# All 31 convolution taps on VectorE, with the unit order and the fill table of both mixers rewritten

## What was changed

The eight GpSimd taps, their two buffers and the semaphore go. VectorE runs all 31 taps and then only signals. As it takes one tile after every fourth tap (k = 2, 6, 10, ...), up to eight tiles are now split before the convolution ends. `ORDER`, `FILL` and `PRODUCT_AT` are rewritten; in layer 0 all eight tiles that TensorE has before the convolution's end stand ahead of the matmul of branch D (`d_pd` 8, `c_conv` 0), in layer 1 seven of them behind it (`d_pd` 1, `c_conv` 7).

```diff
@@ -37,7 +37,6 @@
 BQL, BKVL = 256, 128
 CCH, TAPS = 256, 31
 PAD = TAPS // 2
-POOL_TAPS = 8
 WINDOWS = (2, 4, 8, 16)
 DG, DCH = 64, 256
 FFN, NE, ED = 2816, 8, 3584
@@ -63,7 +62,7 @@
 N_OUT = 4
 
 
-ORDER = ('D C B c0 m4 c1 Q m5 K V *c d0 m6 d1 m7 b0 *d b1 m8 *b a0 m9 a1 m11 n2 n0 m10 n1 n3 *a', 'B C D c0 V K c1 Q *c m4 d0 m5 d1 b0 *d m6 b1 m7 *b a0 a1 m9 m10 m8 m11 *a')
+ORDER = ('D C B c0 m4 c1 Q m5 K V *c d0 m6 d1 m7 b0 *d b1 m8 *b a0 m9 a1 n2 n0 m11 m10 n1 n3 *a', 'B C D V c1 c0 K Q *c d0 m5 d1 m4 *d b0 m6 b1 m7 *b a0 a1 m9 m10 m8 m11 *a')
 
 
 def mixer_units(l):
@@ -206,40 +205,40 @@
 
 
 FILL = {
-    "c_in": (4, 5),
-    "c_glu": (1, 1),
-    "d_pd": (5, 5),
-    "c_conv": (3, 3),
-    "c_ln": (2, 1),
-    "c_op": (0, 0),
+    "c_in": (4, 4),
+    "c_glu": (1, 2),
+    "d_pd": (8, 1),
+    "c_conv": (0, 7),
+    "c_ln": (1, 1),
+    "c_op": (1, 0),
     "b_z0": (2, 1),
     "b_zT0": (1, 0),
-    "b_up0": (2, 1),
+    "b_up0": (2, 0),
     "b_T0": (0, 1),
     "b_sm0": (1, 1),
-    "b_pT0": (1, 1),
-    "b_o0": (2, 1),
-    "b_z1": (1, 3),
-    "b_zT1": (3, 1),
-    "b_up1": (0, 1),
-    "b_T1": (0, 0),
-    "b_sm1": (1, 2),
-    "b_pT1": (2, 1),
+    "b_pT0": (1, 0),
+    "b_o0": (2, 2),
+    "b_z1": (1, 1),
+    "b_zT1": (3, 0),
+    "b_up1": (0, 3),
+    "b_T1": (1, 1),
+    "b_sm1": (1, 1),
+    "b_pT1": (1, 2),
     "b_o1": (0, 0),
     "a_n0": (0, 0),
     "a_T0": (0, 0),
     "a_sm0": (2, 2),
-    "a_wT0": (1, 0),
-    "a_o0": (2, 1),
-    "a_n1": (7, 5),
+    "a_wT0": (2, 0),
+    "a_o0": (1, 1),
+    "a_n1": (6, 5),
     "a_T1": (1, 0),
-    "a_sm1": (2, 2),
-    "a_wT1": (0, 0),
-    "a_o1": (2, 1),
+    "a_sm1": (1, 2),
+    "a_wT1": (1, 0),
+    "a_o1": (3, 1),
 }
 
 
-PRODUCT_AT = [{"b_T0": 2, "b_up1": 3, "a_n0": 1}, {"b_up0": 2, "b_up1": 3, "a_n0": 1}]
+PRODUCT_AT = [{"b_T0": 2, "b_up1": 3, "a_n0": 1}, {"b_up0": 2, "b_zT1": 3, "a_n0": 1}]
 BR_LO = {3: 2, 2: 4, 1: 6, 0: 8}
 
 
@@ -368,8 +367,6 @@
         kpe_c = place("kpe_c", [P, BROPE])
         glu_p = place("glu_p", [P, 2, G, P + 2 * PAD], at=q_at)
         conv = place("conv", [P, 2, G, P], at=q_at + 4 * 2 * G * (P + 2 * PAD))
-        conv_p = place("conv_p", [P, 2, G, P], at=q_at + 4 * 2 * G * (2 * P + 2 * PAD))
-        tap = place("tap", [P, G, P], at=q_at + 4 * 2 * G * (3 * P + 2 * PAD))
         lnz = place("lnz", [P, G, CCH], at=q_at + 8192)
         pdT = place("pdT", [P, G, 2, P], at=kc_at)
         hdT = place("hdT", [P, 2, G, P], at=kc_at + 2048)
@@ -463,7 +460,7 @@
             "b_zsq b_zrstd b_z b_zT b_zT_sb b_up b_heads b_kpe b_sq b_nst b_rstd b_qk b_T b_T_sb b_scores b_nmx "
             "b_exp b_rinv b_pT b_pT_sb b_o b_o_sb b_oT "
 
-            "c_th c_glu c_T c_T_sb c_taps c_conv c_back c_mv c_rstd c_z c_zth c_act c_zT glu_zero "
+            "c_th c_glu c_T c_T_sb c_conv c_back c_mv c_rstd c_z c_zth c_act c_zT glu_zero "
             "d_pd d_pd_sb d_hd d_hd_sb "
 
             "br_hi br_lo br_used a_gated mg_ready mg_T gb_psum gb_sb x_ready "
@@ -668,19 +665,6 @@
                     load_layer(0)
                     load_b_weights(0)
 
-                pool.wait_ge(S["c_T_sb"], 2 * (l + 1))
-                for c in range(2):
-                    for k in range(TAPS - POOL_TAPS, TAPS):
-                        w = colp[:, l, 20 + 2 * k + c:21 + 2 * k + c]
-                        if k == TAPS - POOL_TAPS:
-                            chain(pool.tensor_scalar(conv_p[:, c, :, :], glu_p[:, c, :, k:k + P], w, None, ALU.mult))
-                            continue
-                        chain(pool.tensor_scalar(tap[:], glu_p[:, c, :, k:k + P], w, None, ALU.mult))
-                        ins = pool.tensor_tensor(conv_p[:, c, :, :], conv_p[:, c, :, :], tap[:], ALU.add)
-                        if c and k == TAPS - 1:
-                            ins.then_inc(S["c_taps"], 1)
-                        else:
-                            chain(ins)
                 pool.wait_ge(S["c_mv"], l + 1)
                 for g in range(G):
                     ins = power(rln[:, g:g + 1], mv[:, 2 * g + 1:2 * g + 2], 1, 1.0)
@@ -1404,7 +1388,7 @@
                 for c in range(2):
                     chain(dve.tensor_scalar(conv[:, c, :, :], glu_p[:, c, :, 0:P], colp[:, l, 20 + c:21 + c],
                                             colp[:, l, 16 + c:17 + c], ALU.mult, ALU.add), back=c)
-                for k in range(1, TAPS - POOL_TAPS):
+                for k in range(1, TAPS):
                     for c in range(2):
                         w = colp[:, l, 20 + 2 * k + c:21 + 2 * k + c]
                         chain(dve.scalar_tensor_tensor(conv[:, c, :, :], glu_p[:, c, :, k:k + P], w, conv[:, c, :, :],
@@ -1414,9 +1398,8 @@
                         run(tiles[:1])
                         tiles = tiles[1:]
 
-                dve.wait_ge(S["c_taps"], l + 1)
                 dve.wait_ge(S["dve_order"], order[0])
-                dve.tensor_tensor(conv[:], conv[:], conv_p[:], ALU.add).then_inc(S["c_conv"], 1)
+                dve.sem_inc(S["c_conv"], 1)
                 run(tiles)
 
                 for g in range(G):
```

## What the kernel has to compute

```python
glu = c_in[..., :C_CH] * jax.nn.sigmoid(c_in[..., C_CH:])            # C_CH = 256
conv = lax.conv_general_dilated(
    glu, lp['c_dw'][:, None, :], window_strides=(1,),                # 31 taps, depthwise
    padding=[(C_CONV_WIDTH // 2, C_CONV_WIDTH // 2)],
    dimension_numbers=('NWC', 'WIO', 'NWC'), feature_group_count=C_CH) + lp['c_dw_b']
out_c = jax.nn.silu(layer_norm(conv, lp['c_ln_g'], lp['c_ln_b'])) @ lp['c_w_o']
...
mod = (jax.nn.silu(cvec) @ lp['ada_w'] + lp['ada_b'])                # the adaLN units m, n
a_q, a_k, a_v, b_q, b_kv, b_kpe, c_in, d_in, gate_logits = split_columns(m @ lp['w_in'], IN_SPLIT)
...
merged = (gates[..., 0, :] * out_a + gates[..., 1, :] * out_b
          + gates[..., 2, :] * out_c + gates[..., 3, :] * out_d)
```

## The kernel as it stood

| | |
|---|---|
| median of three runs | 1895.06 us |
| profiled execution | 1899.18 us, span 1897.4 us |
| TensorE busy | 1771.2 us (93%) |
| VectorE busy | 1345.4 us (71%) |
| ScalarE busy | 1099.9 us (58%) |
| GpSimd busy | 224.4 us (12%) |
| mixer of layer 0, mixer of layer 1 | about 45 to 358 us, 563 to 880 us |
| chain that ended last: TensorE, VectorE, DMA | 75%, 9%, 5% |

### Its profile

How to read it: one execution, slowest core, us unless ns; L and a number is a source line. 1 busy time by engine, 2 the same in 40 slices (tenths; PEclk the granted TensorE clock), 3 DMA queues, 4 the chain that set the end, 5 groups by cost and what they waited for, 6 DMA issues and landing times.

```text
span 1897.4 us, 22144 instructions
## 1 busy us (share of the span) xinstructions
PE 1771.2 (93%) x8214; PEld 1393.7 (73%) x8214; DVE 1345.4 (71%) x1032; ACT 1099.9 (58%) x1026; POOL 224.4 (12%) x242
## 2 busy tenths in 40 slices
PE   5989997899989898788999999999999999999978
PEld 2867764678878666556878887887878888778856
DVE  1774555545457645554788888888888888888897
ACT  2535434544344344333777777777787777777754
POOL 2430112300004401001200000000000000000180
PEclk8999997999999999978999999999999999999999
DMA  9655677795546465632999999999999999999995
GB/s 329 221 201 203 215 262 243 228 334 191 178 125 205 151 222 200 222 115 101 356 364 366 382 361 380 370 365 384 361 377 373 365 386 357 378 370 368 381 332 198
DMA packets 234951, 546.43 MB, mean 288 GB/s; under 512 B 9668, under 2 KB 16312, under 8 KB 234896
## 3 DMA queue, kind: packets, MB, share of 16 engines
q1 hardware_dynamic: 227552, 523.09, 77.4%
q0 software_dynamic: 6992, 22.45, 3.5%
q10 hardware_dynamic: 352, 0.15, 0.0%
HBM read 537.10 MB, written 21.14 MB: 294 GB/s over the span
## 4 chain that ended last, share of the span: by engine, by line
PE 75%; DVE 9%; DMA 5%; ACT 5%; issue 4%; POOL 1%; SPq 0%; ACTq 0%; DVEq 0%
PE B L1771 19%; PE B L1773 18%; PE B L1772 18%; PE X L1771 4%; PE X L1773 4%; PE X L1772 4%; DVE lo L1251 3%; DVE conv L1410 2%; DMA raw<-in_moe_w 2%; ACT hi L830 2%; PE B L1835 2%; DMA raw<-in_ffn_w 1%; PE X L2184 1%; DMA raw<-in_w_in 1%; DMA raw<-in_ada_w 1%
## 5 line engine op out<-in xcount | busy, mean ns | idle before, releaser
L1251 DVE TENSOR_TENSOR lo<-raw,hi 128x2048 fp32r<-128x2048 f32 (+2 forms) x443 | 1015.4, 2307 | 225.2 <-ACT hi L830 221.1
L830 ACT CAST hi<-raw 128x2048 fp32r<-128x2048 f32 (+2 forms) x443 | 841.2, 1903 | 426.8 <-PE B L1773 304.5
L1771 PE MATMUL B<-hi,xg_hi 128*128 128x512 f32 x896 | 361.8, 404 | 16.1 <-DVE lo L1251 8.6
L1772 PE MATMUL B<-lo,xg_hi 128*128 128x512 f32 x896 | 350.9, 392 | 0.0
L1773 PE MATMUL B<-hi,xg_lo 128*128 128x512 f32 x896 | 350.8, 392 | 0.0
L1771 PE MATMUL B<-hi,hT_hi 128*128 128x512 f32 (+2 forms) x704 | 276.7, 393 | 16.3 <-DVE lo L1251 9.5
L1772 PE MATMUL B<-lo,hT_hi 128*128 128x512 f32 (+2 forms) x704 | 270.5, 384 | 0.0
L1773 PE MATMUL B<-hi,hT_lo 128*128 128x512 f32 (+2 forms) x704 | 270.3, 384 | 0.0
L1771 PEld LDWEIGHTS B<-hi,xg_hi 128*128 128x128 f32 x896 | 168.9, 188 | 71.8 <-DVE lo L1251 28.9
L1773 PEld LDWEIGHTS B<-hi,xg_lo 128*128 128x128 f32 x896 | 168.8, 188 | 36.9
L1772 PEld LDWEIGHTS B<-lo,xg_hi 128*128 128x128 f32 x896 | 169.3, 189 | 32.2
(11 more groups left out here) (330 smaller groups left out, 1578.0 us busy)
## 6 DMA issues: line engine op xcount, KB each, us to landing
raw<-in_moe_w SPq DMA_DIRECT2D x336, 1024.0 KB, 5.4
raw<-in_ada_w SPq DMA_DIRECT2D x48, 1024.0 KB, 6.0
raw<-in_w_in SPq DMA_DIRECT2D x48, 1024.0 KB, 5.1
raw<-in_ffn_w SPq DMA_DIRECT2D x33, 1024.0 KB, 5.1
raw<-in_w_out SPq DMA_DIRECT2D x8, 1024.0 KB, 4.9
xrows<-in_tables POOLq DMA_DIRECT2D x12, 512.0 KB, 11.2
yrows<-in_tables POOLq DMA_DIRECT2D x12, 512.0 KB, 28.6
raw<-in_a_w_o SPq DMA_DIRECT2D x4, 1024.0 KB, 12.4
```

The lines of the kernel that those rows point to most:

```text
L830: act.copy(hi[:, h, 0:n], raw[:, s, 0:n]).then_inc(S["hi_ready"], 1)
L1251: dve.tensor_tensor(lo[:, s, 0:n], raw[:, s, 0:n], hi[:, h, 0:n].bitcast(F32), ALU.subtract).then_inc(S["lo_ready"], 1)
L1771: pe.matmul(out, s_hi, w_hi, start=start, stop=False)
L1772: pe.matmul(out, s_hi, w_lo, start=False, stop=False)
```

## Forecast, written ahead of the run

VectorE was taken to set the pace in the Conformer branch, with TensorE nearly filled too. The terms summed to between 7 us gained and 4 us lost, likeliest 3 us gained: 1892 us, range 1878 to 1908.

## On the chip

Change in run time: -0.65%.

The changed kernel takes 1881.46 us (median of 9 runs, 1875.32 to 1887.37) against 1894.04 us (9 runs, 1887.26 to 1899.73, the three of the page before among them) for the kernel before: a ratio of 0.9935 with a 95% interval of 0.9917 to 0.9953, so 12.3 us (1894.04 x 0.0065) less. The profiled execution took 1877.91 us, with a span of 1876.1 us.

The account below looks back on a forecast made before the run.

Parts of the forecast that it names:

- That VectorE sets the pace in the Conformer branch, and feeds TensorE its tiles: Conformer branch of each mixer: VectorE busy 49.77 of 57 us and 54.11 of 58, its queue also giving TensorE weight halves.
- That GpSimd, and not the chain of dependent taps, makes a tap cost 0.65 us: Convolution taps: VectorE and GpSimd hinder each other, so a tap costs 0.58 to 0.65 us beside GpSimd.
- The chain: Rival for the taps: 0.65 us is their chain's latency; 60 take 39 us, 10 us more per layer, time 1915 us.
- The price of a tap without GpSimd: VectorE's convolution: 60 taps at 0.47 to 0.50 us take 28 to 30 us, likeliest 1 us longer per layer.
- What the waits are worth: First layer: part of TensorE's 6.8 us of waits for splits can go, as splits follow every eight quicker taps.
- That the convolution would end some us later and TensorE wait there: Convolution's end: some us later, as the last tiles are split before it; TensorE may wait there instead.
- That the shifted fills could win or lose a few us each: Placement: the other shifted fills can win or lose a few us each.
- That the expert stage is not touched: Expert stage, more than half of the time: the change does not touch it.

## Looking back

### Why the forecast held in its direction, and missed in its size

The forecast was 1892 us, 1878 to 1908, against 1881.46 measured. The time lies in the range, but the gain was put at 3 us and is 12.3; a gain of over 0.5%, which came, had a chance of only 0.30, less than the 0.42 for a time within 0.5%. The sum behind the forecast ran from 7 us gained to 4 us lost, and 12.3 lie outside it. That the wider range took the time in is luck: no term of the sum reached so far.

**The main cause of the gain.** GpSimd's eight taps slowed the 23 that VectorE made beside them and so held back the splits that stand between the taps; TensorE waited for its tiles and then ran at a lower clock. With the taps moved to VectorE alone, under the old order, the kernel took 1886.30 us, 7.8 us of the 12.3 (ratio 0.9959, 0.9936 to 0.9982). The stages show 8.8 us for it: 4.6 in layer 1's convolution stage (51.2 to 46.6 us from first to first transpose, with 2.7 us of TensorE's waits for split tiles gone), 0.8 and 3.4 in layer 0's convolution and the norm behind it. More than the bare waits comes back, because the clock fell behind them. Before, in layer 1, TensorE waited 1.9 us from 627.2 us on, and in the two stretches behind it the view of the engines by stretch (length, busy us of TensorE, its weight loads, VectorE, ScalarE and GpSimd, the granted clock, DMA share, GB/s) was

```profile
628.00:633.00 5.00, 3.89 (x12) 3.12 (x13) 5.00 (x10) 2.11 (x2) 2.50 (x2) 0.74 0.65 210
633.00:638.00 5.00, 5.00 (x22) 4.05 (x21) 4.86 (x3) 1.44 (x1) 0.00 (x0) 0.92 0.12 11
```

0.74 and 0.92 of full speed (2.4 GHz), so partly at the lower level of 1.2 GHz: from 630.3 to 633.7 us matmuls start 0.43 us apart instead of 0.23. Without that wait the clock is 1.00 in the whole stage: in the kernel after, with the taps alone, and with all taps on VectorE and the new order in one of the two layers. With the new order alone, GpSimd's taps kept, the wait is there and the clock 0.97, as before. In the norm stage of layer 0 the clock rose from 0.92 to 1.00.

**That VectorE sets the pace in the Conformer branch, and feeds TensorE its tiles: right.** One round is eight tap instructions and one split tile. In layer 1 of the kernel before it took 7.5 us, from one split to the next (start, duration):

```profile
604.08 2.28 DVE L1251 TENSOR_TENSOR lo<-raw,hi 128x2048 fp32r<-128x2048 f32 x1
606.28 5.37 DVE L1410 SCALAR_TENSOR_TENSOR conv<-glu_p,colp,conv 128x256 f32<-128x256 f32 x8
611.58 2.28 DVE L1251 TENSOR_TENSOR lo<-raw,hi 128x2048 fp32r<-128x2048 f32 x1
```

In the kernel after it takes 5.4 us:

```profile
601.64 2.28 DVE L1235 TENSOR_TENSOR lo<-raw,hi 128x2048 fp32r<-128x2048 f32 x1
603.84 3.25 DVE L1394 SCALAR_TENSOR_TENSOR conv<-glu_p,colp,conv 128x256 f32<-128x256 f32 x8
607.01 2.28 DVE L1235 TENSOR_TENSOR lo<-raw,hi 128x2048 fp32r<-128x2048 f32 x1
```

TensorE makes 24 matmuls, 0.227 us from start to start, for such a tile, which is also 5.4 us. Of a tile's two halves only `lo` comes from VectorE, and that is the one for which TensorE waited. VectorE was slower than its consumer and now keeps up with it.

**That GpSimd, and not the chain of dependent taps, makes a tap cost 0.65 us: right.** The chain was the rival that would have made the kernel slower (1915 us), and the trace after rules it out: with the chain unchanged and GpSimd silent a tap comes every 0.40 us. With GpSimd's eight taps put back beside an otherwise unchanged VectorE, sixteen take 10.43 us instead of 6.43 and the kernel 1900.17 us instead of 1881.46.

**The price of a tap without GpSimd: the term that failed.** I priced 60 taps at 0.47 to 0.50 us each, 28 to 30 us, and so expected VectorE's work on the convolution to last about 1 us longer in each layer. They take 24.3 us in layer 0, against 27.8 us for 44 and the add, and 24.4 against 27.5 in layer 1. The 0.50 came from a group of eight (628.89 to 632.85 us) in which GpSimd was still working up to 630.6, and the 0.47 is the length of one record, which overlaps the next; the distance between starts, 0.40, was what counted. So this work became 3.5 and 3.1 us shorter instead of 1 us longer.

**What the waits are worth: the other term that was too small.** I had counted TensorE's waits for splits in layer 0, 6.8 us, of which a part "can go". With the taps moved alone they fell to 2.7 us, in the change to 2.1. The 2.7 us of such waits in layer 1 and the clock were not in the sum at all.

**That the convolution would end some us later and TensorE wait there: the first half wrong, the second right in layer 0 and small.** Counted from the start of the stage, the convolution ends at 39.6 us instead of 40.2 in layer 0 and at 44.7 instead of 45.1 in layer 1. TensorE waits 1.85 us for it in layer 0 (nothing before), since it no longer waits for the splits ahead of it (2.3 us before) and comes there earlier; this is more than paid for behind it. In layer 1 there is no such wait.

**That the shifted fills could win or lose a few us each: too vague, and it hid the second cause.** The new tables alone, with GpSimd's taps kept, gave 1890.88 us, 4.3 us less (0.9956 to 0.9998). It lies mostly in branch B of layer 1, which took 102.3 us before and 96.9 with the new tables alone. With all taps on VectorE and the new tables in that layer only it took 96.8 us: TensorE's gaps fell from 9.3 to 6.4 us in sum, and its busy time from 93.1 to 90.3 us, at a clock of 1.00 instead of 0.97. That could not be summed without following each tile to its step, but I should have priced the gaps of that stage instead of setting them to nothing. What the new tables of layer 0 are worth stays open. That the expert stage is not touched was right: 1018 to 1021 us in all seven traces.

### What to carry to other kernels

Before giving part of a VectorE loop to GpSimd, price the loop with GpSimd beside it: here VectorE spent 27.8 us on 44 tap instructions and the final add beside GpSimd, and 24.3 us on 60 without it. Read an instruction's price in a dense queue from start to start in a stretch where the neighbour is silent, not from a record's length or a mixed group. And where two engines run in step, compare one round of the feeder with one round of the consumer; here a feeder that was 2.1 us slower in each round left its consumer waiting 2.7 us, and cost it another 1.9 us at a lower clock.

### What the hardware showed

VectorE's taps and GpSimd's instructions slow each other in the trace, in a fixed pattern. VectorE's timeline of the kernel before, one period of three taps:

```profile
82.12 0.95 DVE L1410 SCALAR_TENSOR_TENSOR conv<-glu_p,colp,conv 128x256 f32<-128x256 f32 x1
...
83.00 0.69 DVE L1410 SCALAR_TENSOR_TENSOR conv<-glu_p,colp,conv 128x256 f32<-128x256 f32 x1
...
83.62 0.47 DVE L1410 SCALAR_TENSOR_TENSOR conv<-glu_p,colp,conv 128x256 f32<-128x256 f32 x1
```

GpSimd's timeline in the same kernel:

```profile
76.45 2.55 POOL L679 TENSOR_TENSOR conv_p<-conv_p,tap 128x256 f32<-128x256 f32 x1
...
82.06 0.73 POOL L679 TENSOR_TENSOR conv_p<-conv_p,tap 128x256 f32<-128x256 f32 x1
82.89 0.98 POOL L678 TENSOR_SCALAR tap<-glu_p,colp 128x256 f32<-128x256 f32 x1
83.95 0.74 POOL L679 TENSOR_TENSOR conv_p<-conv_p,tap 128x256 f32<-128x256 f32 x1
```

GpSimd's pair of instructions repeats every 1.9 us, and three taps fit into it, 0.63 us each in place of 0.40; two of the three are stretched, the third is not. It works in the other direction too: while a split of 2.28 us held VectorE from 76.12 us, GpSimd's add took 2.55 us instead of 0.74. What surprised me is that neither side is shut out: with short instructions on both, VectorE loses a third of its rate or more (a tap every 0.60 to 0.67 us instead of 0.40) for as long as GpSimd works. The Trainium skill, "SBUF — State Buffer", section "Who interferes with whom", says that a VectorE instruction with two SBUF inputs contends with a GpSimd instruction that reads SBUF, and that whichever comes second waits until the first is done. By that rule each tap that meets a GpSimd instruction would be held for the rest of it. The trace agrees in part. The first tap starts within GpSimd's add (82.06 to 82.79 us) and ends 0.28 us behind it, as if held; but the second ends about 0.2 us before the record of the GpSimd instruction that it meets (82.89 to 83.87 us), and the third starts within that record and takes its 0.47 us all the same. So in this trace not every tap is held to the end of the record beside it. GpSimd's records are rough, by the profile's own account, so the runs show how much the two cost each other, and not the mechanism.

Branch A of layer 1, unchanged in order, took 76.9 to 83.1 us in seven traces, one of each kernel, at granted clocks of 0.93 to 0.82. That alone is half of a 12 us effect, and a reason to trust medians and repeated stages over one pair of spans.
